# Second cross attention's values: from fp32 products of whole slabs to three f32r passes from split slabs

## What was changed

The last four slabs of kv1 (its values) become split slabs. The memory of layer 1, m1, is itself split into m1_hi (ScalarE) and m1_lo (VectorE), and TensorE makes the values in three f32r passes, with the memory as the weights and the slab's 256 columns as the moving operand. The keys (slabs 0 to 3 of kv1) and all of kv0 stay in fp32. The first two of the new split slabs are loaded ahead of some whole ones, in the place that the first two of pc_out had, and earlier by four whole slabs.

```diff
 def whole(n):
-    return ORDER[n][0] in ("ada", "kv0", "kv1")
+    stage, s = ORDER[n]
+    return stage in ("ada", "kv0") or stage == "kv1" and s < 4
...
-ROUND = 16 + ADA_FIRST
+ROUND = 12 + ADA_FIRST
...
-LOADS = [_n for _n in range(NSLAB) if _n not in (AT["pc_out", 0], AT["pc_out", 1])]
-LOADS[LOADS.index(WHOLE_SLABS[ROUND - 6]):LOADS.index(WHOLE_SLABS[ROUND - 6])] = [AT["pc_out", 0], AT["pc_out", 1]]
+LOADS = [_n for _n in range(NSLAB) if _n not in (AT["kv1", 4], AT["kv1", 5])]
+LOADS[LOADS.index(WHOLE_SLABS[ROUND - 6]):LOADS.index(WHOLE_SLABS[ROUND - 6])] = [AT["kv1", 4], AT["kv1", 5]]
...
+        m1_hi = at("m1_hi", [P, DT, MEM], xa_at, f32r)
+        m1_lo = at("m1_lo", [P, DT, MEM], h_at + size([P, DT, T]) + size([P, DT // 2, T]), f32r)
...
+            def memory_values(s):
+                n = AT["kv1", s]
+                pe.wait_ge(lo_done, splits_before(n) + 1)
+                if s == 4:
+                    pe.wait_ge(mem_lo, DT)
+                wh, wl = view(w_hi[pair_of(n)], DT, 256), view(w_lo[pair_of(n)], DT, 256)
+                for j in range(2):
+                    c = slice(j * P, (j + 1) * P)
+                    slab_tile("kv1", n, 2 * s + j, kv_place(16 + 2 * s + j), DT,
+                              lambda k: (m1_hi[:, k, c], m1_lo[:, k, c]), lambda k: (wh[:, k, :], wl[:, k, :]), free=False)
...
             for s in range(8):
-                memory(1, s)
+                (memory if s < 4 else lambda layer, s: memory_values(s))(1, s)
...
# ScalarE
-                if ORDER[n] in (("pc_out", 0), ("pc_out", 1)):
+                if ORDER[n] in (("kv1", 4), ("kv1", 5)):
                     act.wait_ge(slab_half, 2 * (WHOLE_SLABS[ROUND - 3 + 2 * (k % 2)] + 1))
...
                 kv_out(1, s)
                 if s == 0:
                     pooled_out((2, 3))
+                    for i in range(DT):
+                        a(m1_hi[:, i, :], m1[:, i, :], ACT.Copy).then_inc(mem_hi, 1)
+                if s in (1, 3, 4, 5):
+                    split(AT["kv1", {1: 4, 3: 5, 4: 6, 5: 7}[s]])
...
# VectorE
             conv(len(todo))
+            for i in range(DT):
+                dve.wait_ge(mem_hi, i + 1)
+                low(m1_lo[:, i, :], m1[:, i, :], m1_hi[:, i, :]).then_inc(mem_lo, 1)
+            split(AT["kv1", 4])
             dve.wait_ge(cv_summed, 4)
             for i in range(4):
                 dve.wait_ge(cv_ready, i + 1)
                 stt(cv[:, i, :], bank[4][:, :], -1.0 / (4 * P), cv[:, i, :], MUL, ADD).then_inc(xc_ready, 1)
+            split(AT["kv1", 5])
             dve.wait_ge(ln_sqrt, 1)
             link(nc.vector.reciprocal(rstd[:, :], rstd[:, :]))
             for i in range(4):
                 tt(cv[:, i, :], cv[:, i, :], rstd[:, :], MUL).then_inc(ln_norm, 1)
+            split(AT["kv1", 6])
+            split(AT["kv1", 7])
             split(FIRST["pc_out"])
```

More of the change, by code:

```diff
@@ L411, in build @@
         m1_done = sem("m1_done")
+        mem_hi = sem("mem_hi")
+        mem_lo = sem("mem_lo")
         fin_done = sem("fin_done")
```

## The program it belongs to

```python
def memory_cross_attention(h, m, wq, wkv, wo):
    b, t, _ = h.shape
    q = (h @ wq).reshape(b, t, XA_HEADS, XA_HEAD_DIM)
    k, v = jnp.split(m @ wkv, 2, axis=-1)
    ...
    p = jax.nn.softmax(s, axis=-1).astype(v.dtype)
    o = jnp.einsum("bhtm,bmhd->bthd", p, v).reshape(b, t, D_MODEL)
    return o @ wo

# layer l: memory_cross_attention(rmsnorm(x, norm_xa_g[l]), rmsnorm(mem, norm_mem_g[l]), xa_wq[l], xa_wkv[l], xa_wo[l])
```

## The kernel as it stood

| what | value |
|---|---|
| median of 3 runs | 1821.38 us (1820.3 to 1822.42) |
| profiled execution, its own time | 1820.83 us |
| profiled execution, span in the trace | 1819.1 us |
| TensorE (PE) busy | 1761.4 us, 97% of the span |
| VectorE (DVE) busy | 1011.5 us, 56% |
| ScalarE (ACT) busy | 672.6 us, 37% |
| chain that ended last | PE 87%, of which line 862 (the matmul helper) 86% |

### Its profile

The page is one execution under the profiler, slowest core; times in us unless marked ns, Lnnn a source line. Parts: engine busy times, 40 slices in busy tenths (PEclk is TensorE's granted clock), DMA queues, the critical chain, the costliest instruction groups (busy, mean ns, idle before and its releaser), DMA issues.

```text
span 1819.1 us, 21457 instructions
## 1 busy us (share of the span) xinstructions
PE 1761.4 (97%) x8255; PEld 1399.7 (77%) x8255; DVE 1011.5 (56%) x1391; ACT 672.6 (37%) x1064; POOL 82.0 (5%) x86
## 2 busy tenths in 40 slices
PE   7999999999999999988989999999999999999987
PEld 6788888688888888855557868888888878876776
DVE  5797353465555523566774545655554346454576
ACT  6211342443333313224663344333332112344453
POOL 1000000000000000014540000000000000000000
PEclk9999999999999999999999999999999999999998
DMA  6287235122233232210013202233222322212001
GB/s 196 89 259 234 75 109 162 47 93 93 92 98 108 88 110 81 85 43 14 21 46 116 93 23 93 93 100 107 92 92 92 100 86 93 70 53 70 24 24 47
DMA packets 155702, 164.20 MB, mean 90 GB/s; under 512 B 2966, under 2 KB 151887, under 8 KB 155375
## 3 DMA queue, kind: packets, MB, share of 16 engines
q1 hardware_dynamic: 155008, 162.51, 27.7%
q0 software_dynamic: 240, 0.53, 0.2%
q10 hardware_dynamic: 383, 0.19, 0.0%
HBM read 159.81 MB, written 3.15 MB: 90 GB/s over the span
## 4 chain that ended last, share of the span: by engine, by line
PE 87%; DVE 6%; ACT 3%; issue 1%; DMA 1%; POOL 0%; SPq 0%; DVEq 0%; ACTq 0%
PE bank L862 86%; ACT sw_p L1495 1%; DMA x_nat<-in_x_dram 1%; ACT w_hi L1495 1%; DVE sw_p L2564 1%; DVE nmax L2371 1%; DVE nmax L2567 1%; ACT mla_p L1495 0%; DVE w_lo L1932 0%; PE bank L1223 0%; DVE sq L2365 0%; ACT mla_p_b L1495 0%; DVE mla_q L2362 0%; DVE x L2554 0%; DVE cv L2037 0%
## 5 line engine op out<-in xcount | busy, mean ns | idle before, releaser
L862 PE MATMUL bank<-h_hi,w_hi 128*128 128x512 f32 (+1 forms) x1464 | 579.1, 396 | 6.8 <-DVE w_lo L1932 4.1
L862 PE MATMUL bank<-h_lo,w_hi 128*128 128x512 f32 (+1 forms) x1464 | 571.4, 390 | 0.0
L862 PE MATMUL bank<-h_hi,w_lo 128*128 128x512 f32 (+1 forms) x1464 | 571.3, 390 | 0.0
L1932 DVE TENSOR_TENSOR w_lo<-w_raw,w_hi 128x2048 fp32r<-128x2048 f32 (+4 forms) x136 | 278.7, 2050 | 311.7 <-ACT w_hi L1495 311.4
L1495 ACT ACTIVATE w_hi<-w_raw 128x2048 fp32r<-128x2048 f32 (+4 forms) x136 | 231.5, 1704 | 381.4 <-PE bank L862 375.8
L862 PEld LDWEIGHTS bank<-h_hi,w_hi 128*128 128x128 f32 (+1 forms) x1464 | 275.4, 188 | 71.8 <-issue 10.5
L862 PEld LDWEIGHTS bank<-h_lo,w_hi 128*128 128x128 f32 (+1 forms) x1464 | 275.6, 188 | 58.8 <-issue 2.4
L862 PEld LDWEIGHTS bank<-h_hi,w_lo 128*128 128x128 f32 (+1 forms) x1464 | 275.4, 188 | 58.6
L862 PE MATMUL bank<-g_hi,w_hi 128*128 128x512 f32 x352 | 136.9, 389 | 0.0
L862 PE MATMUL bank<-g_lo,w_hi 128*128 128x512 f32 x352 | 136.9, 389 | 0.0
L862 PE MATMUL bank<-g_hi,w_lo 128*128 128x512 f32 x352 | 136.9, 389 | 0.0
(11 more groups left out here) (340 smaller groups left out, 2048.1 us busy)
## 6 DMA issues: line engine op xcount, KB each, us to landing
w_raw<-in_ffn_w_up_dram SPq DMA_DIRECT2D x44, 1024.0 KB, 5.1
w_whole<-in_xa_wkv_dram SPq DMA_DIRECT2D x16, 1024.0 KB, 5.5
w_raw<-in_ffn_w_down_dram SPq DMA_DIRECT2D x16, 1024.0 KB, 5.1
w_raw<-in_w_in_dram SPq DMA_DIRECT2D x13, 1024.0 KB, 5.3
w_whole<-in_w_ada_dram SPq DMA_DIRECT2D x12, 1024.0 KB, 7.5
w_raw<-in_xa_wq_dram SPq DMA_DIRECT2D x8, 1024.0 KB, 5.2
w_raw<-in_xa_wo_dram SPq DMA_DIRECT2D x8, 1024.0 KB, 5.1
w_raw<-in_pc_w_in_dram SPq DMA_DIRECT2D x6, 1024.0 KB, 6.0
```

Source lines behind the costliest of these rows:

```text
L862: return nc.tensor.matmul(o, w, v, start=start, stop=stop, **kw)
L1932: return tt(lo_, v, hi.bitcast(f32), SUB)
```

## A guess before measuring

The prediction took TensorE to bound the kernel, busy 97% of the span. Its own work falls 4.4 us and a wait adds 0.4, net -4.0 us: 1817.4 us, range 1815.8 to 1820.6.

## Timing with the edit

The kernel needs nearly the same time, 0.24% less.

| | before | after |
|---|---|---|
| median | 1820.34 us (13 runs, 1819.35 to 1822.42) | 1815.92 us (13 runs, 1815.43 to 1818.48) |
| ratio | 1 | 0.9976 (95% interval 0.9968 to 0.9985) |
| profiled execution's span | 1819.1 us | 1814.8 us |
| TensorE busy | 1761.4 us | 1754.1 us |

The kernel became 0.24% faster, some 4.4 us; the interval stands for 2.7 to 5.8 us. The times of one kernel spread over up to some 5 us, so the ratios in this document are the recorded estimates over all runs of both kernels, and need not be the quotient of two medians.

What follows compares the result with a forecast made beforehand.

Steps and rivals of the forecast that it cites:

- the first term: Values of the second cross attention: 192 f32r matmuls (23.0 us) replace 128 fp32 halves (27.4 us), about 4.4 us less on TensorE.
- The wait for the third slab: Third value slab: VectorE's low part ends at 205.8 us, TensorE wants it at 205.4; 0.4 us of waiting.
- The loads: Raw slabs now loaded earlier among the whole ones: no waiting taken for them.
- the strongest way to the other side: ScalarE's layer norm ahead of splits: slabs 6, 7, pc_out's first wait 4.6 us each, 13.8 total; 1830.8 us; slower 0.08.

## Looking back

### Why the prediction was right

**The main cause.** The gain is TensorE's own work in the values: 64 products of 0.357 us, each three f32r passes, in place of 64 fp32 products of 0.432 us, 4.8 us less, of which 0.3 us went into one late split. With nothing but the matmuls of the values put back to fp32, and every new load, split and copy kept, the kernel took 0.9999 of the time before (0.9990 to 1.0009). The stretch from the layer norm sum to pc_out then lasted 31.48 us, as before the change, against 26.98 us with it.

**The sum.** The prediction took 0.214 us for one fp32 half out of the stage itself, and 0.12 us for an f32r matmul of 256 columns out of another stage of the same kernel that has this very form: 4.4 us less on TensorE, 4.0 us with 0.4 us taken off for a wait. The trace shows 4.8 us less and a wait of 0.3 us, and the stretch shrank by 4.50 us. Half of what the first term lacks comes from one reading: it let the stage end at pc_out's first record, which starts 0.2 us early, and so got 0.214 us for a half that takes 0.216. The rest is that an f32r matmul takes 0.119 us and not 0.12. Both errors made the forecast cautious.

The forecast of 1817.4 us was 4.0 us below the 1821.4 us then known for the kernel before, a median of three runs. Over thirteen runs that kernel stands at 1820.34 us, and measured side by side the difference is 4.4 us, ratio 0.9976 (0.9968 to 0.9985). So the gain was forecast well, but the measured 1815.92 us lies only 0.1 us above the low end of the predicted range: 1.0 us of the 1.5 us between it and the forecast comes from the base, and 0.4 us from the sum.

How a count alone misleads here: the page "FP8 and Floating Point Precision" of the Trainium skill (section "TensorE Precision Notes") has true FP32 as 4 passes through the array. An estimate from that page, three passes for four, would take a quarter off 27.6 us, 6.9 us. The measured 4.5 us is less: an f32r pass starts 0.119 us after the one ahead of it, where a quarter of the fp32 product's 0.432 us is 0.108 us. No run here shows the four passes one by one; the trace records an fp32 product as two halves of 0.216 us.

**The wait for the third slab.** A slab of weights is split into a high part by ScalarE and a low part by VectorE before TensorE can use it. The prediction named the one place where a split would be late, the third value slab, since VectorE comes to its low part only behind the reciprocal and four products of the layer norm, and took 0.4 us for it. It is the only hitch in the trace after the change: the low part ends at 206.98 us, the matmul starts at 207.04 us, and the slab's first two matmuls together come 0.29 us late. The mechanism was right, and the term too small to matter.

**The loads.** No wait was taken for the slabs loaded earlier, and none is there: from 88 us to the layer norm sum TensorE's only idle time is one gap of 0.8 us, which the kernel before has too, and with the fp32 matmuls put back the stretch is the same to the hundredth.

**What the strongest way to the other side got wrong.** The prediction's strongest way to a slower kernel let the splits fall behind the layer norm's work on ScalarE and counted three slabs that wait 4.6 us each, 13.8 us in all. With the high part of the third value slab put behind the layer norm's silu, a single slab waited, 3.3 us, and the later ones caught up; but the granted clock then fell to 1.2 GHz for about 16 matmuls, which added 1.5 us. That was enough: ratio 1.0003 (0.9994 to 1.0012), no gain left. So the direction of that risk was right and its mechanism wrong, one wait and a slow clock instead of three waits; no forecast of these runs had the clock in it.

**How near the limit it is.** With one of the three passes left out, 64 of 192 matmuls fewer, which is 64 x 0.119 = 7.6 us of TensorE's work, the stretch shrank by 0.43 us only: TensorE waited 4.0 us for the third slab's split, ran at half clock for about 5 us behind it, and waited again, 0.9 us, for pc_out's first split. At three passes the splits just fit; where TensorE was made faster, nearly all of it went into waiting for splits and into the slow clock behind the wait.

### What to carry to other kernels

Price a matmul by the distance between starts of the same form elsewhere in the same trace, not by its passes, its columns or the duration of its record: here that gave 4.4 us for TensorE's own work where the trace shows 4.8. Take the distance within a run of one form, since the first record of another form behind it can start early. When work moves to engines that are idle on average, lay their instructions out in order against the moment at which each result is wanted; one instruction in the wrong place on a ScalarE that is idle for most of the span undid all of it. And count a wait on TensorE for more than its length: see what the granted clock does behind it.

### What the runs showed of the hardware

- Three f32r passes cost 0.357 us for a product of 128 x 128 by 256 columns, and fp32 costs 0.432 us: 17% less, since single f32r matmuls start 0.119 us apart where a quarter of the fp32 product is 0.108 us.
- In two runs a wait of TensorE cost more than itself. After 3.3 us without a matmul the granted clock fell to 0.50 about 1.5 us after work had begun again; after 4.0 us it stood at 0.50 already when work began. In both, matmuls of 256 columns then started 0.213 us apart, which cost 1.5 us and 2.2 us in sum. The page "TensorE: Matmul & The Clock Gate" of the Trainium skill (section "Wait — 56ns, not 53.3ns?") puts the distance between starts of back-to-back matmuls at N / 1.2 GHz on the slow clock and N / 2.4 GHz + 2.5 ns on the fast one. An estimate from it for N = 256 is 213 ns, which the trace shows, and 109 ns, where the f32r matmuls of this kernel take 119 ns and the measurement decides.
- The record of the first f32r matmul behind fp32 ones starts early: before the change pc_out's first starts 0.03 us after the last fp32 half, whose like are 0.216 us apart, and its second 0.42 us after the first, where 0.23 us is usual. Together the two are at their usual place, so the change of form cost nothing that the trace shows.
